# Squares of the samples' first MLP layer on VectorE instead of GpSimd, with single operations moved in every engine's order

**Profile.** The page is one execution under the profiler, slowest core; times in us unless marked ns, Lnnn a source line. Parts: engine busy times, 40 slices in busy tenths (PEclk is TensorE's granted clock), DMA queues, the critical chain, the costliest instruction groups (busy, mean ns, idle before and its releaser), DMA issues.

```text
span 904.1 us, 14264 instructions; the slowest of 8 cores (894.8 to 904.1 us)
## 1 busy us (share of the span) xinstructions
PE 839.1 (93%) x4168; PEld 399.8 (44%) x4168; DVE 462.7 (51%) x725; ACT 408.1 (45%) x667; POOL 221.0 (24%) x379
## 2 busy tenths in 40 slices
PE   2868799989899999999799999999999999999997
PEld 1433545545544444444344444444444444444443
DVE  4698788999723315531724555735436742321014
ACT  4675898787433315411435556213463520333011
POOL 6143313665224312111032202002233200033100
PEclk9988999999999999999999999999999999999999
DMA  9994577987677697788395453436465324564542
GB/s 208 211 215 125 119 251 151 195 150 149 154 197 186 134 218 171 160 200 186 103 317 186 164 187 120 158 105 211 155 182 153 110 79 140 166 208 152 170 132 93
DMA packets 74090, 150.76 MB, mean 167 GB/s; under 512 B 8608, under 2 KB 8736, under 8 KB 73248
## 3 DMA queue, kind: packets, MB, share of 16 engines
q1 hardware_dynamic: 54576, 99.18, 35.5%
q0 software_dynamic: 14832, 31.73, 21.1%
q10 hardware_dynamic: 4608, 18.96, 6.7%
HBM read 142.69 MB, written 31.52 MB: 193 GB/s over the span
## 4 chain that ended last, share of the span: by engine, by line
PE 78%; DMA 8%; DVE 6%; issue 5%; ACT 1%; POOL 1%; DVEq 0%; ACTq 0%; SPq 0%; POOLq 0%
PE ps L499 25%; PE ps L522 19%; PE ps L404 14%; PE ps L536 7%; PE ps L487 7%; DMA sb_ring<-wscr 3%; PE ps L448 2%; DMA sb_ring<-wall 2%; PE ps L387 2%; DMA wscr<-sb_ring 1%; DMA sb_xsl<-xl 1%; DVE sb_t_xc L1630 1%; PE ps L461 1%; PE ps L455 1%; DVE sb_t_i L1784 1%
## 5 line engine op out<-in xcount | busy, mean ns | idle before, releaser
L499 PE MATMUL ps<-sb_hT,sb_ring 128*128 128x512 bf16 (+1 forms) x896 | 175.6, 352 | 4.8 <-DMA sb_ring<-wscr 2.4
L1117 ACT ACTIVATE sb_rl<-ps 128x512 bf16<-128x512 f32 (+1 forms) x160 | 86.2, 553 | 134.5 <-PE ps L499 113.4
L404 PE MATMUL ps<-sb_hT,sb_ring 128*128 128x512 bf16 (+1 forms) x512 | 118.2, 382 | 10.1 <-DVE sb_t_xb L1735 3.8
L499 PEld LDWEIGHTS ps<-sb_hT,sb_ring 128*128 128x128 bf16 x896 | 87.2, 98 | 89.1 <-issue 11.1
L522 PE MATMUL ps<-sb_ring,sb_uT 128*128 128x512 bf16 x464 | 110.7, 379 | 1.4 <-ACT sb_rl L1117 1.1
L1028 ACT ACTIVATE sb_junk<-sb_xsl 128x1024 bf16<-128x1024 f32 x46 | 48.4, 1052 | 133.5 <-DVE sb_xsl L1622 129.2
L2625 POOL TENSOR_TENSOR sb_uT<-sb_rl 128x512 bf16<-128x512 bf16 x64 | 69.6, 1089 | 148.1 <-ACT sb_rl L1117 139.2
L1622 DVE TENSOR_TENSOR sb_xsl<-ps,sb_xsl 128x512 f32<-128x512 f32 (+1 forms) x48 | 41.2, 866 | 114.8 <-PE ps L536 86.5
L1622 DVE TENSOR_TENSOR sb_uT<-sb_rl 128x512 bf16<-128x512 bf16 x64 | 30.6, 485 | 110.3 <-ACT sb_rl L1117 99.0
L499 PE MATMUL ps<-sb_hT,sb_uS 128*128 128x512 bf16 x384 | 85.3, 379 | 0.0
L404 PEld LDWEIGHTS ps<-sb_hT,sb_ring 128*128 128x128 bf16 x512 | 50.5, 100 | 72.9 <-issue 21.4
(11 more groups left out here) (121 smaller groups left out, 1040.0 us busy)
## 6 DMA issues: line engine op xcount, KB each, us to landing
sb_ring<-wscr SPq DMA_DIRECT2D x168, 256.0 KB, 3.4
sb_uS<-wscr SPq DMA_DIRECT2D x116, 256.0 KB, 3.3
sb_ring<-wall POOLq DMA_DIRECT2D x68, 256.0 KB, 6.3
wscr<-sb_ring SPq DMA_DIRECT2D x68, 256.0 KB, 4.8
sb_xsl<-xp ACTq DMA_DIRECT2D x16, 512.0 KB, 5.8
sb_xsl<-xl ACTq DMA_DIRECT2D x6, 1024.0 KB, 10.9
yp<-sb_xsl POOLq DMA_DIRECT2D x10, 512.0 KB, 4.9
sb_uT<-wall POOLq DMA_DIRECT2D x16, 256.0 KB, 25.2
```

The costliest lines, as they stand in the source:

```text
L404: ins = mm(out=bank_ap(b, N), lhsT=w[:, kc * 128:(kc + 1) * 128], rhs=h_ap(t, False, kc, col0, N), start=(kc == 0), stop=(kc == 7))
L499: ins = mm(out=bank_ap(b, t.N), lhsT=w[:, kc * 128:(kc + 1) * 128], rhs=h_ap(t, True, kc, 0, t.N), start=(kc == 0), stop=(kc == 7))
L1117: eng.activation(out=rl[:, (k % 3) * 512:(k % 3) * 512 + t.N], in_=bank_ap(state["bank"]["up", t, fc], t.N), func=AF.Relu).then_inc(a_relu, 1)
```

**Old kernel.**

| what | before |
|---|---|
| median of 3 runs | 906.1 us (903.92 to 906.14) |
| profiled execution, own time | 905.6 us |
| its span (slowest core) | 904.1 us |
| PE busy | 839.1 us (93%) |
| DVE busy | 462.7 us (51%) |
| ACT busy | 408.1 us (45%) |
| POOL busy | 221.0 us (24%) |
| spans of the 8 cores | 894.8 to 904.1 us |

**Reference program.**

```
# one layer, for prompts (4 x 4096 rows) and samples (32 x 64 rows), D_MODEL = 1024
h = rms_norm(x, norm1_g)
g_b, g_c, x_a, x_l, g_l = split(h @ w_in)              # 5 x 512 columns
out_a = g_b * conv3_causal(g_c * x_a)
out_b = rg_lru(conv4_causal(x_l) + b) * gelu(g_l)      # gates, then a scan along the rows
x = x + concat([out_a, out_b]) @ w_out
x = x + square(relu(rms_norm(x, norm2_g) @ w_up)) @ w_down     # hidden width 4096
y = rms_norm(x, norm_f_g)
```

**Patch.** The 32 squares of S move from GpSimd's program to VectorE's. Both engines use the same `tensor_tensor` of `rl` with itself, and the counts that TensorE and ScalarE wait for follow. Beside that, the programs of all five engines list the same operations in another order, over the whole kernel. Excerpts:

```diff
             def squared(t, fc):                       # TensorE, ahead of `down`
                 if t is S:
-                    pe.wait_ge(p_sq, fc + 1)
+                    pe.wait_ge(v_sq, fc + 1)
                 elif fc % 2 == 0:
-                    pe.wait_ge(v_sq, 16 * MS.index(t) + fc // 2 + 1)
+                    pe.wait_ge(v_sq, 32 + 16 * MS.index(t) + fc // 2 + 1)
                 else:
-                    pe.wait_ge(p_sq, 32 + 16 * MS.index(t) + fc // 2 + 1)
+                    pe.wait_ge(p_sq, 16 * MS.index(t) + fc // 2 + 1)
...
# ScalarE, relu(t, fc)
                     if o < 32:
-                        act.wait_ge(p_sq, o + 1)
+                        act.wait_ge(v_sq, o + 1)
                     elif o % 2 == 0:
-                        act.wait_ge(v_sq, (o - 32) // 2 + 1)
+                        act.wait_ge(v_sq, 32 + (o - 32) // 2 + 1)
                     else:
-                        act.wait_ge(p_sq, 32 + (o - 32) // 2 + 1)
+                        act.wait_ge(p_sq, (o - 32) // 2 + 1)
...
# VectorE's order (the squares of S are at 0, 1-2, 3, 4-5, 6-7, 8, ... 20 up to scan(M0, 3); 21 to 31 behind it)
+            hT1(M0, 0)
+            sq(S, 0)
+            ig(L2, 1)
+            for n in range(1, 3):
+                sq(S, n)
             scale1(M0, 1)
...
             scan(M0, 3)
-            mixb(M0, 3)
+            for n in range(1, 4):
+                mixb(M0, n)
+            sq(S, 21)
             res(M0, 0)
+            for n in range(22, 24):
+                sq(S, n)
...
# GpSimd's order
-            cast_ring(0)
-            tail(L0, 3)
-            fix0(0)
-            state_x(S, 1)
-            cast_in(19)
-            add(L1, 0)
-            fix0(1)
-            cast_wout(0)
-            add(L1, 1)
...
+            tail(L1, 3)
+            cast_wout(2)
             cast_ring(0)
+            add(L3, 1)
+            cast_wout(3)
+            state_x(S, 3)
...
-            sq(S, 0)
-            cast_ring(7)
-            for n in range(1, 3):
-                sq(S, n)
-            for n in range(8, 10):
-                cast_ring(n)
-            sq(S, 3)
...
# TensorE's order (before: up(S, 0) behind gate(L2, 1, 0); up(S, 8) behind gate(L3, 1, 1))
             xl(L3, 0, 5)
-            xl(L3, 1, 4)
-            gate(L2, 1, 0, 7)
-            up(S, 0)
+            xl(L3, 1, 2)
+            gate(L2, 0, 1, 5)
+            gate(L2, 1, 0, 4)
+            for n in range(0, 2):
+                up(S, n)
+            gate(L2, 1, 1, 6)
+            up(S, 2)
...
# SyncE's order
             first_rows()
-            for n in range(0, 2):
-                ring_back(n)
-            store_state(S)
-            for n in range(12, 14):
+            ring_back(0)
+            for n in range(12, 17):
                 in_back(n)
...
+            store_state(S)
+            for n in range(78, 80):
                 ring_back(n)
```

More of the change, by code:

```diff
@@ new lines, in tensor_program @@
+            gate(L2, 1, 1, 6)
+            up(S, 2)
+            gate(L2, 2, 0, 7)
+            tp1(M0, 0, 2)
+            gate(L2, 2, 1, 5)
+            up(S, 3)
+            gate(L2, 3, 0, 6)
+            gate(L2, 3, 1, 5)
+            conv(L3, 0, 7)
+            tp1(M0, 1, 5)
+            up(S, 4)
+            tp1(M0, 2, 4)
+            conv(L3, 1, 2)
+            for n in range(5, 8):
+                up(S, n)
+            gate(L3, 0, 0, 2)
+            gate(L3, 0, 1, 5)
+            xl(L3, 2, 4)
@@ new lines, in tensor_program @@
+            xl(L3, 3, 6)
+            tp1(M0, 3, 4)
+            gate(L3, 1, 0, 7)
+            up(S, 8)
+            gate(L3, 1, 1, 7)
+            up(S, 9)
+            xl(M0, 0, 5)
+            xl(M0, 1, 6)
+            for n in range(10, 12):
+                up(S, n)
+            xa(M0, 0, 6)
+            gc(M0, 0, 2)
+            gate(L3, 2, 0, 5)
+            up(S, 12)
+            gate(L3, 2, 1, 6)
+            gate(L3, 3, 0, 5)
+            gate(L3, 3, 1, 4)
+            up(S, 13)
+            gl(M0, 0, 7)
@@ L679, in tensor_program @@
+            gate(M0, 0, 0, 2)
+            gate(M0, 0, 1, 5)
+            for n in range(14, 16):
+                up(S, n)
+            gate(M0, 1, 0, 2)
+            gate(M0, 1, 1, 4)
+            xl(M0, 2, 6)
+            gb(M0, 0, 5)
+            xa(M0, 1, 4)
+            gc(M0, 1, 2)
+            gl(M0, 1, 6)
+            for n in range(16, 18):
+                up(S, n)
+            xl(M0, 3, 5)
             for n in range(18, 20):
                 up(S, n)
-            gate(M0, 2, 0, 6)
@@ L682, in tensor_program @@
[L682 to L685, removed]
-            gc(M0, 2, 6)
[L687 to L692, removed]
+            gb(M0, 1, 5)
+            xa(M0, 2, 7)
+            gc(M0, 2, 6)
+            for n in range(20, 22):
+                up(S, n)
+            gate(M0, 2, 0, 4)
+            gate(M0, 2, 1, 2)
+            gate(M0, 3, 0, 6)
@@ L693, in tensor_program @@
+            gate(M0, 3, 1, 5)
+            gl(M0, 2, 7)
             gb(M0, 2, 4)
             xa(M0, 3, 6)
[L695 to L699, removed]
+            up(S, 22)
+            gc(M0, 3, 5)
+            up(S, 23)
+            gl(M0, 3, 4)
+            gb(M0, 3, 6)
+            for n in range(24, 26):
                 up(S, n)
             out(M0, 0, 6)
+            up(S, 26)
+            out(M0, 1, 6)
@@ L702, in tensor_program @@
+            tp1(M1, 0, 5)
             up(S, 27)
-            out(M0, 1, 6)
-            tp2(M0, 0, 2)
-            tp1(M1, 0, 5)
+            tp2(M0, 0, 4)
             out(M0, 2, 6)
@@ L751, in tensor_program @@
             gl(M1, 1, 6)
[L752 to L755, removed]
+            xl(M1, 3, 7)
+            for n in range(2, 4):
+                down_last(M0, 0, n)
+            gb(M1, 1, 7)
             for n in range(4, 6):
@@ L1309, in scalar_program @@
                 mult(L2, n)
-            relu(S, 4)
+            xc0(L3, 0)
             for n in range(2, 4):
                 a2(L2, n)
-            mult(L2, 2)
-            relu(S, 5)
-            mult(L2, 3)
+            for n in range(2, 4):
+                mult(L2, n)
+            for n in range(4, 6):
+                relu(S, n)
             xc0(L3, 1)
@@ L1417, in scalar_program @@
                 relu(M0, n)
+            x_load(M1, 1)
+            for n in range(7, 10):
+                relu(M0, n)
             norm1(M1, 1)
-            for n in range(7, 32):
+            for n in range(10, 32):
                 relu(M0, n)
@@ L1471, in scalar_program @@
                 fin(S, n)
-            for n in range(0, 9):
+            for n in range(0, 10):
                 relu(M1, n)
@@ L1475, in scalar_program @@
                 x_load(M2, n)
-            for n in range(9, 13):
+            for n in range(10, 14):
                 relu(M1, n)
@@ L1593, in scalar_program @@
                 th(M3, 3, n)
-            aa(M3, 3)
+            functions("exp_and_others")
+            for n in range(2, 4):
+                aa(M3, n)
             a2(M3, 2)
@@ L1944, in vector_program @@
-            for n in range(0, 2):
+            b(L0, 0)
+            scan(L0, 0)
+            b(L0, 1)
+            ig(S, 1)
+            pb(S, 1)
+            xb(S, 2)
+            b(L0, 2)
+            for n in range(1, 3):
                 scan(L0, n)
-            xb(S, 2)
-            for n in range(2, 4):
-                b(L0, n)
+            ya(S, 1, 0)
+            xb(S, 3)
             for n in range(0, 2):
                 hL(L2, 1, n)
-            scan(L0, 2)
-            b(S, 0)
-            pb(S, 1)
+            tap(S, 2, 1)
@@ L1970, in vector_program @@
+            xb(L1, 1)
+            tap(S, 3, 3)
+            xb(L1, 2)
+            ya(S, 1, 1)
+            xcb(S, 3)
+            ya(S, 1, 2)
+            scan(S, 1)
             mixa(S, 1)
-            for n in range(2, 4):
-                tap(S, 3, n)
-            scan(S, 1)
-            xcb(S, 3)
             xcb(L1, 0)
+            for n in range(0, 2):
+                hL(L3, 0, n)
             mixb(S, 1)
-            xb(L1, 3)
             ig(S, 2)
             for n in range(0, 2):
-                hL(L3, 0, n)
@@ L2052, in vector_program @@
             hT1(M0, 1)
+            b(L2, 0)
+            hT1(M0, 2)
+            scan(L2, 0)
+            for n in range(1, 3):
+                b(L2, n)
+            scan(L2, 1)
             xcb(L3, 0)
-            for n in range(0, 3):
-                b(L2, n)
-            for n in range(0, 3):
-                scan(L2, n)
+            b(L2, 3)
+            scan(L2, 2)
+            sq(S, 3)
+            scale1(M0, 3)
             xb(L3, 2)
             xcb(L3, 1)
-            scale1(M0, 3)
@@ L2079, in vector_program @@
-            b(L3, 0)
-            xcb(L3, 3)
-            pb(M0, 0)
-            tap(M0, 0, 3)
-            xcb(M0, 0)
-            for n in range(1, 3):
-                tap(M0, 1, n)
-            ig(L3, 2)
-            tap(M0, 1, 3)
-            xcb(M0, 1)
-            scan(L3, 0)
```

(158 more changed lines are left out.)

1592 lines of the change are left out of this document (732 added, 860 removed).

**Forecast.** It took full DMA queues before 100 us, VectorE from about 150 to 228 us and TensorE after 250 us as bounds. 906.1 + 2 (squares) - 0.5 (casts) - 4 (early stretch) = 903.6 us, range 895 to 913.

**After the run.** Change in run time: -1.1%.

| what | before | after |
|---|---|---|
| median of 3 runs | 906.1 us (903.92 to 906.14) | 895.8 us (894.86 to 896.14) |
| ratio | | 0.9893 (95% interval 0.9874 to 0.9911) |
| spans of the 8 cores, profiled execution | 894.8 to 904.1 us | 885.7 to 894.2 us |
| PE busy | 839.1 us | 829.9 us |
| DVE busy | 462.7 us | 455.9 us |

The change makes the kernel 1.07% faster, 9.7 us of 906.1 by the ratio; the two medians differ by 10.3 us. VectorE took over 32 operations and is busy for less time than before.

A forecast was written before the change was run, and what follows sets the result against it.

The forecast's parts named there:

- the first stage: Before 100 us, DMA queues full: deferring the casts of the first three MLP weight chunks saves TensorE 4 us of idle time.
- the term for the squares: About 150 to 228 us, VectorE setting the pace: taking over the 32 squares of S makes this stage 2 us slower, net.
- A square on VectorE takes 0.28 us, 21 of them on the path, 6 us: VectorE, before M0's last scan: 21 squares of S at an estimated 0.28 us each add about 6 us to the path.
- About 4 us come back as VectorE's operations shorten; net 2 us slower: About 150 to 228 us: without GpSimd's squares VectorE's taps, convolution and other forms shorten, returning 4 us; net 2 us slower.
- the sum: Whole kernel: 906.1 + 2 - 0.5 - 4 = 903.6 us, from VectorE's stage, GpSimd's casts and the early DMA-bound stretch.
- GpSimd's casts no longer queue behind squares that wait for relu, 0.5 us: GpSimd: weight casts no longer stand behind squares of S that wait for ScalarE, a gain put at 0.5 us.
- After 250 us little can change: After 250 us: TensorE is nearly always busy, so little can change there; no gain or loss was entered.
- The strongest other side: No early gain; squares make VectorE wait for ScalarE's relu, delaying TensorE by 6 us: about 912 us; chance of slower 0.33.

**Why the prediction had the direction right and the size wrong.**

The prediction was 903.6 us, the measurement 895.8 us. That is inside the range of 895 to 913, 0.8 us from its lower end, with a gain four times the 2.5 us forecast. The direction came out right partly by luck: the term that carried it, 4 us in the first stage, had a wrong reason, and the term for the squares had the wrong sign.

The main cause of the outcome has two parts of about 4.5 us each. The first is the new order of the operations up to about 130 us, before any square of S. With all engines in the changed order up to there and in the order of before from there on, the kernel took 902.1 us (ratio to before 0.9949, 4.6 us).

The second is that GpSimd no longer does the 32 squares, and so no longer lengthens VectorE's operations. With the squares put back on GpSimd and everything else as changed the kernel took 901.5 us (0.9943), 0.50% or 4.5 us of the gain lost. With the squares on VectorE but GpSimd squaring a constant at the same places it took 903.0 us (0.9942). With GpSimd only waiting at those places it took 896.8 us (0.9884). So the work on GpSimd is the price, not its place behind ScalarE's relu. In the run with the constant TensorE's waits for VectorE from 130 to 250 us grew from 4.6 to 10.7 us (mean of eight cores), and its waits for weight casts went from 1.8 us to nothing: the work acts through VectorE, not through GpSimd's delayed casts.

In the order of before the same move is worth less, 1.8 us (904.2 us, 0.998). By the lead at fixed points of the traces the gain adds up from 4.4 us of the first stage, 2.6 us between 130 us and M0's MLP, and about 3 us behind it; of the last the times show nothing clear of their intervals.

These rows of before, VectorE, core 6, 130 to 250 us (busy, mean, idle before), are what the next list compares with:

```profile
L1630 DVE SCALAR_TENSOR_TENSOR sb_t_xc<-sb_t_xb,sb_par,sb_t_xc 128x512 f32<-128x512 f32 x24 | 18.5, 791 | 0.5
L1784 DVE TENSOR_TENSOR_SCAN sb_t_i<-sb_t_xb,sb_small,sb_t_xc 128x512 f32<-128x512 f32 x10 | 13.6, 1385 | 0.0
L1626 DVE TENSOR_SCALAR sb_hb<-sb_xsl,sb_stat 128x1024 bf16<-128x1024 f32 x12 | 10.5, 871 | 1.3 <-DVE sb_stat L1681 0.2
L1630 DVE SCALAR_TENSOR_TENSOR sb_t_xc<-sb_t_i,sb_t_xc 128x512 f32<-128x512 f32 x12 | 9.5, 815 | 0.3 <-ACT sb_t_i L1065 0.3
L1622 DVE TENSOR_TENSOR sb_t_xc<-sb_t_xc,sb_t_i 128x512 f32<-128x512 f32 x12 | 8.8, 751 | 1.4 <-ACT sb_t_i L1099 1.2
L1630 DVE SCALAR_TENSOR_TENSOR sb_a_tA<-sb_a_pb,sb_par,sb_a_tA 128x512 f32<-128x512 f32 x8 | 7.3, 909 | 0.4
L1755 DVE CAST sb_t_i<-sb_t_xc 128x512 bf16<-128x512 f32 x11 | 6.4, 583 | 0.9 <-ACT sb_t_xc L1050 0.3
```

And three of these forms in the changed kernel:

```profile
L1621 DVE TENSOR_TENSOR sb_t_xc<-sb_t_xc,sb_t_i 128x512 f32<-128x512 f32 x12 | 8.0, 681 | 0.0
L1629 DVE SCALAR_TENSOR_TENSOR sb_a_tA<-sb_a_pb,sb_par,sb_a_tA 128x512 f32<-128x512 f32 x8 | 5.9, 736 | 0.1
L1754 DVE CAST sb_t_i<-sb_t_xc 128x512 bf16<-128x512 f32 x11 | 4.4, 414 | 0.0
```

Point by point:

- *A square on VectorE takes 0.28 us, 21 of them on the path, 6 us.* The size of one holds: 279 ns.
- *About 4 us come back as VectorE's operations shorten; net 2 us slower.* This is the step that failed. It priced two forms from rows and put the rest at about half a microsecond. In the stretch from 130 to 250 us of core 6 the means of seven forms fell: taps 791 to 739, the scan's input 815 to 680, its product 751 to 681, the normalised rows 871 to 757, the bf16 casts 583 to 414, mixer A's convolution 909 to 736, the scans 1385 to 1272 ns. With their counts (24, 12, 12, 12, 11, 8, 10) that is 1.3 + 1.6 + 0.8 + 1.4 + 1.9 + 1.4 + 1.1 = 9.5 us, more than the 8.2 us of all 32 squares. With the squares moved and no other order changed, VectorE's busy time in that stretch fell from 107.70 to 106.59 us, squares included. The whole stretch from 130 us to M0's MLP, move and order together, came out 5.3 us faster by the times (0.9949 less 0.9891) and 2.6 us by the traces, where the sum had it 1.5 us slower.
- *What the move is worth depends on the order.* In the order of before, the move alone gave 904.2 us (0.998, 1.8 us); in the changed order the same squares are worth 4.5 us. The prediction treated move and order as terms to be added. Part of the difference is that the changed order without the move loses 2.5 us of its lead between the first relu and M0's MLP (4.8 to 2.3 us). Another part may be that VectorE idles in front of the squares for 1.1 to 3.3 us in the order of before and for 0.0 us in the changed one, on seven cores of eight. Which operations make the difference was not tried.
- *GpSimd's casts no longer queue behind squares that wait for relu, 0.5 us.* The run with waits and no work gave no loss, so this term is nothing that can be measured. The casts can still be a limit: at about 175 us TensorE waits 5.9 us at once for one on core 6 of the changed kernel, and 0.6 to 2.0 us on the other cores.
- *The first stage gives 4 us because the first weight casts leave the full DMA queues.* The size was near (4.6 us) by luck, the reason was not. These casts deferred alone brought the DMA share at 50 to 75 us from 0.94 to 0.75, as expected, and TensorE did no more there (87 matmuls against 89); the time was 907.1 us (0.9984, 0.9959 to 1.001). Three loads moved ahead alone gave 1.000, and GpSimd's whole new order alone showed no gain on undisturbed cores. With all engines changed TensorE's matmuls in that window rose to 102 and its granted clock from 0.88 to 0.95. Whether one of the other engines' orders does it or several together was not tried, and the cause of this half stays open.
- *After 250 us little can change.* By times that holds: with the order of before from M0's MLP on the ratio is 0.9891, with the changed one 0.9893. The traces have about 3 us there, which the intervals neither show nor exclude; up to 1.7 us of it can be the granted clock, 0.992 against 0.975 from 400 to 500 us (an estimate from these two).
- *The strongest other side: the squares make VectorE wait for relu and hold TensorE back by 6 us, 912 us.* It didn't happen in the changed order: VectorE idled 0.0 us in front of the squares on seven cores and 1.1 us on one. The wait went the other way. ScalarE's relus waited 5.7 to 6.1 us for squares on every core, against 1.5 to 4.0 us before, and TensorE's waits for ScalarE still fell from 3.3 to 1.8 us (mean of eight cores, 130 to 250 us).

The Trainium skill, GPSIMD Engine Reference, section Specifications, says that GpSimd's SBUF interfaces are shared with VectorE, with contention for VectorE instructions in a 2-port mode or with two SBUF inputs. The trace agrees in which operations are hit: with GpSimd's extra work the taps and the scan, which read two tensors from SBUF, went from 739 to 804 and from 1272 to 1356 ns, and the 128x1024 ones with an input in PSUM stayed at 1214 and 1216 ns.

**What to carry to other kernels.**

An elementwise operation on GpSimd beside a full VectorE isn't free help: here 32 squares of 745 ns on GpSimd cost VectorE's own operations 9 us, more than the 8 us that VectorE needs for the squares. That alone made VectorE's busy time about even; how much the kernel gains by it depended on the order around it, 1.8 or 4.5 us. Before moving work between the two, price every SBUF-only form of VectorE in the busy stretch against a calm one, not the largest two. And a change of order on all engines can hold a gain that the first single moves don't show (here 4.6 us, against about 1 us and nothing), so cut the whole program at one point in time first, and only then look for the operations.

**What the runs showed of the hardware.**

- A GpSimd square of 128x256 bf16 lengthens most VectorE operations that run beside it and have all operands in SBUF. In the kernel before, on eight cores from 130 to 250 us, taps took 745 ns with GpSimd idle and 990 ns on average (731 to 2031) beside a square, normalised rows 753 and 1264 ns. GpSimd's squares of a constant did the same to operations on other data (normalised rows 753 and 979 ns, VectorE's own squares 282 and 610 ns). The start and end of a GpSimd operation are rough in the profile.
- Operations with an operand in PSUM are untouched by it (1218 and 1213 ns), and GpSimd's small copies and DMA issues didn't lengthen the taps, before or after the change (741 and 740 ns beside them, 745 and 741 ns with GpSimd idle).
- The same square of 128x256 bf16 took 279 ns on VectorE and 745 ns on GpSimd, 2.7 times as long. The Trainium skill, GPSIMD Engine Reference, section Engine selection, puts elementwise work with two inputs at about twice as slow on GpSimd; the trace has more than that.
- Waiting costs GpSimd's neighbours nothing: 32 added waits left VectorE's taps at 746 ns and the time at 896.8 us.
